# Block 0's turned rows by selection products, with the routing products moved between block 0's up products

## What was changed

Block 0's turned rows are computed on TensorE as products of the normalized rows `ht[t]` with the selection matrix `pick[:, t, 0, :]`, summed over the four token tiles; block 1's rows alone are still gathered by `first`. The counts, first rows, flags, lists and turned gates move behind block 0's up chunks 0, 2 and 3 (`route`), the bias parts from chunks 3 to 6 to chunks 4 to 7. VectorE's and ScalarE's steps are reordered with that. The `keep_busy` products before block 0 are gone. The load of W1 chunk 5, which takes the place of `ht[0]` and `ht[1]`, waits for the selection products, as does that of chunk 3.

```diff
@@ SyncE
-                if t == 2:
-                    sp.wait_ge(h2_stored, 16 * 2)
-                    load_w1(0, 0, RSLOTS + 1)
...
             load_w1(0, 0, RSLOTS)
             sp.wait_ge(h2_stored, 16 * LT)
+            sp.wait_ge(xt_turned, 2)
             load_w1(0, 0, RSLOTS - 1)
+            load_w1(0, 0, RSLOTS + 1)
@@ GpSimd
-            list_tile(1, 0, 2)
+            list_tile(1)
+            list_tile(2)
+            list_tile(3, 0, 2)
             pool.wait_ge(first_ready, 1)
             pool.wait_ge(h2_stored, 16 * LT)
-            gather(firsti[:, 0, 0:1])
-            list_tile(1, 2)
-            list_tile(2)
-            list_tile(3)
+            gather(firsti[:, 1, 0:1])
+            list_tile(3, 2)
             pool.tensor_copy(cur[:, :], firsti[:, 0, :]).then_inc(cur_ready, 1)
-            pool.wait_ge(xt_turned, 2)
-            pool.wait_ge(gathered, 16)
-            gather(firsti[:, 1, 0:1])
@@ ScalarE
             x_columns(3, 1)
+            hi_e(0, 0)
             gate_exp(3)
-            hi_e(0, 0)
             hi_e(0, 1)
...
+            x_high(0)
             hi_e(0, 2)
-            x_high(0)
             hi_e(0, 3)
             act.wait_ge(b2_scaled, 1)
@@ VectorE
             pick_rows(2)
+            place(2)
+            choose(3)
             shift_rows(3)
-            choose(3)
-            gates_of(3)
             pick_rows(3)
-
-            dve.wait_ge(route_step, 1)
...
             lo_e(0, 0)
...
             x_low(0)
-            for j in range(1, KH):
-                lo_e(0, j)
+            lo_e(0, 1)
+            lo_e(0, 2)
+            gates_of(3)
+            place(3)
+            dve.wait_ge(route_step, 1)
+            V.tensor_scalar(small[0:96, 0:1], ps[0:96, 0, 0:1], cst[0:96, C_THR:C_THR + 1], None,
+                            ALU.is_gt).then_inc(flag_ready, 1)
+            dve.wait_ge(route_step, 2)
...
+            V.tensor_tensor(firsti[:, :, 0:1], pad[:, 2:4].unsqueeze(2), ps[:, 1, 1:8:4].unsqueeze(2),
+                            ALU.add).then_inc(first_ready, 1)
+            dve.wait_ge(b2_loaded, 16)
+            dve.wait_ge(vec2, 80)
+            lo_e(0, 3)
+            V.tensor_tensor(b2, b2, F(A_GFB, D)[0:N_EXPERTS, :], ALU.mult).then_inc(b2_scaled, 1)
+            dve.wait_ge(route_step, 3)
...
             for q in range(2):
                 V.scalar_tensor_tensor(out=bias[q], in0=bias[q].bitcast(F32), scalar=low_rows[:, 0:1],
                                        in1=F(A_BSRC, D)[:, q * COL:(q + 1) * COL], op0=ALU.mult,
                                        op1=ALU.add).then_inc(bias_lo, 1)
+            lo_e(0, KH)
+            dve.wait_ge(route_step, 4)
...
-            for j in range(KH, FIRST):
+            for j in range(KH + 1, FIRST):
                 lo_e(0, j)
@@ TensorE
+            def direct_rows(t, q):
+
+                pe.wait_ge(pick_ready, t + 1)
+                pe.wait_ge(n2_done, t + 1)
+                for c in range(4):
+                    k = 4 * q + c
+                    last = mm(ps[:, q, c * P:(c + 1) * P], ht[t][:, k * P:(k + 1) * P], pick[:, t, 0, :],
+                              t == 0 and c == 0, t == LT - 1 and c == 3, True)
+                if t == LT - 1:
+                    last.then_inc(xt_turned, 1)
...
             places(2)
             turn_rows(3, 1)
-            keep_busy(2)
+            pe.wait_ge(route_ready, 1)
+            direct_rows(0, 0)
             logits(3, 1)
-            keep_busy(3)
-            first_rows(2)
+            direct_rows(0, 1)
+            direct_rows(1, 0)
+            direct_rows(1, 1)
             places(3)
-            keep_busy(2)
-            first_rows(3)
...
+            for t in range(2, LT):
+                for q in range(2):
+                    direct_rows(t, q)
+
+            def route(kk):
+                if kk == 0:
+                    pe.wait_ge(xt_lo, 2)
+                    pe.wait_ge(m_ready, 2 * LT)
+                    for t in range(LT):
+                        last = mm(ps[0:96, 0, 0:1], mask3[:, t, :], ones[:, 0:1], t == 0, t == LT - 1)
+                    last.then_inc(route_step, 1)
+                elif kk == 2:
+                    pe.wait_ge(dense_ready, LT)
+                    for t in range(LT):
+                        first_rows(t)
+                    pe.wait_ge(flag_ready, 1)
+                    mm(ps[0:96, 0, 0:1], tri[0:96, 0:96], small[0:96, 0:1], True, True).then_inc(route_step, 1)
+                elif kk == 3:
+                    pe.wait_ge(flag_ready, 2)
...
+                    pe.wait_ge(route_ready, LT)
+                    for t in range(LT):
+                        last = pe.transpose(ps[0:N_EXPERTS, 7, t * P:(t + 1) * P], dense[:, t, 2:2 + N_EXPERTS], ident)
+                    last.then_inc(route_step, 1)
...
-            pe.wait_ge(first_ready, 1)
-            pe.wait_ge(items_ready, 1)
-            keep_busy(3)
-            pe.wait_ge(gathered, 16)
-            turn_x()
-            keep_busy(2)
+            pe.wait_ge(route_ready, LT - 1)
             pe.wait_ge(xt_lo, 1)
 
             def bias_part(kk):
-                t = kk - 3
-                if not 0 <= t < LT:
+                route(kk)
+                t = kk - KH
+                if t < 0:
                     return
...
             up(0, bias_part)
-            pe.wait_ge(gathered, 32)
+            pe.wait_ge(items_ready, 1)
+            pe.wait_ge(first_ready, 1)
+            pe.wait_ge(gathered, 16)
             turn_x()
             turn_act(0)
```

More of the change, by code:

```diff
@@ L896, in next_gather @@
                 pool.wait_ge(xt_turned, i * 2 + 4)
-                pool.wait_ge(gathered, i * 16 + 32)
+                pool.wait_ge(gathered, i * 16 + 16)
                 hold()
@@ L950, in _ @@
             hold()
-            pool.wait_ge(gathered, n_items * 16 + 32)
+            pool.wait_ge(gathered, n_items * 16 + 16)
             hold()
@@ L2101, in _ @@
             pick_rows(2)
+            place(2)
+            choose(3)
             shift_rows(3)
-            choose(3)
-            gates_of(3)
             pick_rows(3)
-            dve.wait_ge(route_step, 1)
[L2108 to L2136, removed]
             lo_e(0, 0)
-            dve.wait_ge(b2_loaded, 16)
-            dve.wait_ge(vec2, 80)
-            V.tensor_tensor(b2, b2, F(A_GFB, D)[0:N_EXPERTS, :], ALU.mult).then_inc(b2_scaled, 1)
             xthi = yhi[:, 0:2, :].rearrange("p a (k n) -> p (a k) n", n=P)
@@ L2195, in _ @@
             x_low(0)
-            for j in range(1, KH):
-                lo_e(0, j)
+            lo_e(0, 1)
[6 more added lines that the diff above has]
+            dve.wait_ge(route_step, 2)
+            firsti = first[:, :, :].bitcast(I32)
+            tl.did(V.tensor_scalar(pad[:, 2:4], ps[:, 1, 0:8:4], pad[:, 1:2], pad[:, 0:1], ALU.mult, ALU.add))
+            tl.did(V.tensor_copy(first[:, 0, 1:2], ps[:, 1, 2:3]))
+            tl.did(V.tensor_copy(first[:, 1, 1:2], ps[:, 1, 7:8]))
+            tl.wait()
+            V.tensor_tensor(firsti[:, :, 0:1], pad[:, 2:4].unsqueeze(2), ps[:, 1, 1:8:4].unsqueeze(2),
[5 more added lines that the diff above has]
+            dve.wait_ge(route_step, 3)
+            tl.did(V.tensor_copy(small[0:96, 1:2], ps[0:96, 0, 0:1]))
+            tl.wait()
+            dve.wait_ge(flag_ready, 1)
+            V.tensor_scalar(small[0:96, 8:8 + OVER + 2], iota[0:96, 0:OVER + 2], small[0:96, 1:2], small[0:96, 0:1],
+                            ALU.is_equal, ALU.mult).then_inc(flag_ready, 1)
             dve.wait_ge(ones_made, 5)
@@ L2203, in _ @@
                                        op1=ALU.add).then_inc(bias_lo, 1)
+            lo_e(0, KH)
+            dve.wait_ge(route_step, 4)
+            for q in range(2):
+                tl.did(V.tensor_copy(items_i[0:1, q * ITEMS:q * ITEMS + N_EXPERTS], iota[0:1, :]))
+                tl.did(V.tensor_copy(items_i[0:1, q * ITEMS + N_EXPERTS:(q + 1) * ITEMS],
+                                     ps[0:1, 0, q * (OVER + 2):(q + 1) * (OVER + 2)]))
+            tl.did(V.tensor_scalar(count_i[0:1, 1:2], ps[0:1, 0, 2 * (OVER + 2):2 * (OVER + 2) + 1], float(N_EXPERTS - 1),
+                                   None, ALU.add))
+            V.tensor_scalar(count_i[0:1, 0:1], ps[0:1, 0, 2 * (OVER + 2):2 * (OVER + 2) + 1], float(N_EXPERTS), None,
+                            ALU.add).then_inc(items_ready, 1)
             dve.wait_ge(gb_hi, 2)
@@ L2757, in _ @@
             turn_rows(3, 0)
-            first_rows(0)
             out_part(3, 1, 1)
-            first_rows(1)
             logits(3, 0)
@@ L2763, in _ @@
             turn_rows(3, 1)
-            keep_busy(2)
+            pe.wait_ge(route_ready, 1)
+            direct_rows(0, 0)
             logits(3, 1)
-            keep_busy(3)
-            first_rows(2)
+            direct_rows(0, 1)
+            direct_rows(1, 0)
+            direct_rows(1, 1)
             places(3)
-            keep_busy(2)
-            first_rows(3)
-            pe.wait_ge(m_ready, 2 * LT)
```

(18 more changed lines are left out.)

## The program it belongs to

```python
def _moe(h, router_w, router_b, w1, b1, w2, b2):
    xt = h.reshape(-1, d)
    logits = (xt @ router_w + router_b).astype(jnp.float32)
    top_val, top_idx = lax.top_k(logits, TOP_K)
    gate = jax.nn.softmax(top_val, axis=-1)
    ...   # pairs sorted by expert, groups padded to 128 rows
    xb = x_pad[row_tok].reshape(n_blocks, MOE_BLOCK, d)

    def expert_block(args):
        xblk, e = args
        hh = xblk @ w1[e] + b1[e]
        glu = jnp.minimum(hh[:, :D_FF], SWIGLU_LIMIT)
        lin = jnp.clip(hh[:, D_FF:], -SWIGLU_LIMIT, SWIGLU_LIMIT)
        act = glu * jax.nn.sigmoid(SWIGLU_ALPHA * glu) * (lin + 1.0)
        return act @ w2[e] + b2[e]
    yb = lax.map(expert_block, (xb, block_e)).reshape(rows, d)
    y = jax.ops.segment_sum(yb * row_gate[:, None].astype(yb.dtype), row_tok, num_segments=t + 1)[:t]
```

## Where the time went without the edit

| | before |
|---|---|
| time, median of 3 (lowest to highest) | 2274.47 us (2274.46 to 2274.99) |
| the profiled execution's own time | 2275.2 us |
| its span in the profile | 2273.4 us |
| PE busy / PEld busy | 98% / 80% |
| DVE / ACT / POOL busy | 78% / 54% / 17% |
| granted TensorE clock, mean | 0.998 |
| chain that ended last | PE 95%; DMA, DVE, POOL, issue, ACT 1% each |

### Its profile

One profiled execution on the slowest core, in us unless ns is written; L12 is line 12 of the kernel. 1 busy time (PEld: TensorE's weight loads), 2 busy tenths in 40 slices (PEclk: granted clock), 3 DMA queues, 4 the chain that ended last, 5 costly groups with the idle time before them and its releaser, 6 DMA issues.

```text
span 2273.4 us, 30491 instructions
## 1 busy us (share of the span) xinstructions
PE 2236.3 (98%) x10681; PEld 1829.3 (80%) x10681; DVE 1767.7 (78%) x1652; ACT 1238.2 (54%) x1154; POOL 378.3 (17%) x328
## 2 busy tenths in 40 slices
PE   7999999999999999999999999999999999999997
PEld 3888888888887887888788888888888888888886
DVE  6756665555656676757899999999999999999996
ACT  6322132222225524632777777777777777777774
POOL 3000000000221131101512121121112121212112
PEclk9999999999999999999999999999999999999999
DMA  8322323131321121246899999999999999999994
GB/s 301 121 93 93 103 83 130 59 135 57 103 93 38 38 75 38 59 149 224 314 358 371 373 366 382 382 372 362 386 364 373 371 364 383 377 368 380 378 370 168
DMA packets 135513, 542.93 MB, mean 239 GB/s; under 512 B 16131, under 2 KB 24467, under 8 KB 101390
## 3 DMA queue, kind: packets, MB, share of 16 engines
q1 hardware_dynamic: 123192, 516.30, 60.0%
q0 software_dynamic: 11952, 21.44, 4.0%
q10 hardware_dynamic: 296, 4.21, 0.5%
HBM read 533.79 MB, written 26.38 MB: 246 GB/s over the span
## 4 chain that ended last, share of the span: by engine, by line
PE 95%; DMA 1%; DVE 1%; POOL 1%; issue 1%; ACT 1%; POOLq 0%; SPq 0%; DVEq 0%; ACTq 0%
PE ps L2239 90%; PE ps L2795 1%; PE ps L2807 1%; PE ps L2586 1%; DMA ar<-h_d,ar 1%; POOL list_d L858 1%; DMA ar<-in_ctx 0%; PE ps L2531 0%; PE ps L2477 0%; DMA ar<-in_diff_lambda 0%; PE ps L2351 0%; DVE nmx L1846 0%; ACT hhi L1001 0%; PE ps L2684 0%; PE ps L2604 0%
## 5 line engine op out<-in xcount | busy, mean ns | idle before, releaser
L2239 PE MATMUL ps<-whi,yhi 128*128 128x512 f32 x1072 | 346.5, 393 | 0.1
L2239 PE MATMUL ps<-hhi,yhi 128*128 128x512 f32 x1072 | 342.6, 389 | 0.0
L2063 DVE TENSOR_TENSOR hlo<-raw,hhi 128x2048 fp32r<-128x2048 f32 x132 | 302.5, 2293 | 47.1 <-ACT hhi L1308 47.1
L1308 ACT ACTIVATE whi<-raw 128x2048 fp32r<-128x2048 f32 x132 | 253.4, 1920 | 99.1 <-PE ps L2239 99.1
L2063 DVE TENSOR_TENSOR wlo<-raw,whi 128x2048 fp32r<-128x2048 f32 x132 | 298.9, 2285 | 3.6 <-ACT whi L1308 2.0
L1308 ACT ACTIVATE hhi<-raw 128x2048 fp32r<-128x2048 f32 x132 | 253.1, 1918 | 76.3 <-PE ps L2239 76.3
L1421 DVE TENSOR_TENSOR wlo<-raw,whi 128x2048 fp32r<-128x2048 f32 x56 | 128.2, 2289 | 159.4 <-ACT whi L970 159.4
L2239 PEld LDWEIGHTS ps<-whi,yhi 128*128 128x128 f32 x1072 | 201.2, 188 | 53.9 <-issue 12.1
L2239 PEld LDWEIGHTS ps<-hhi,yhi 128*128 128x128 f32 x1072 | 201.2, 188 | 41.8
L2239 PE MATMUL ps<-whi,hhi 128*128 128x512 f32 x592 | 233.3, 394 | 0.0
L2239 PE MATMUL ps<-whi,hlo 128*128 128x512 f32 x592 | 230.9, 390 | 0.0
(11 more groups left out here) (354 smaller groups left out, 4251.8 us busy)
## 6 DMA issues: line engine op xcount, KB each, us to landing
raw<-in_exp_w SPq DMA_DIRECT2D x264, 1024.0 KB, 7.9
ar<-in_exp_w SPq DMA_DIRECT2D x132, 1024.0 KB, 7.8
raw<-in_w_in SPq DMA_DIRECT2D x44, 1024.0 KB, 5.1
raw<-in_w_mod SPq DMA_DIRECT2D x22, 1024.0 KB, 6.2
raw<-in_w_br_ret SPq DMA_DIRECT2D x8, 1024.0 KB, 5.2
ar<-in_x SPq DMA_DIRECT2D x8, 512.0 KB, 7.3
raw<-in_w_br_diff SPq DMA_DIRECT2D x4, 1024.0 KB, 5.1
raw<-in_w_out SPq DMA_DIRECT2D x4, 1024.0 KB, 9.9
```

What stands on the lines that cost most here:

```text
L1308: act.activation(e_whi[j % ESPL], e_raw[s], ACT.Copy).then_inc(e_hi, 1)
L2063: V.tensor_tensor(e_wlo[j % ESPL], e_raw[s], e_whi[j % ESPL].bitcast(F32), ALU.subtract).then_inc(e_lo, 1)
L2239: return pe.matmul(out, lhsT, rhs, start=start, stop=stop, skip_group_check=skip)
```

## Expected

TensorE was taken to bound the kernel, so a later block 1 start moves the end. -5.8 + 3.7 + 2.8 + 4.3 + 0.6 + 1.3 = +6.9, taken as 6.5: 2281.0 us, range 2276.5 to 2285.

## On the chip

New time over old: 1.0048, so close to no change.

| | before | after |
|---|---|---|
| time, median (lowest to highest) | 2274.47 us (2273.8 to 2274.99, 5 runs) | 2285.91 us (2284.63 to 2286.95, 5 runs) |
| ratio, after to before | | 1.0048, 95% interval 1.0037 to 1.006 |
| the profiled execution: its time / its span | 2275.2 / 2273.4 us | 2286.82 / 2285.0 us |
| PE busy | 2236.3 us | 2240.6 us |
| granted TensorE clock, mean | 0.998 | 0.994 |

The kernel became slower by 11.4 us. Block 1 starts 12.1 us later, and what follows takes as long as before to within half a microsecond, so all of it lies ahead of block 1.

The account below looks back on a forecast made before the run.

Parts of the forecast that it names:

- the two large waits: In block 0's up products, TensorE idle 2.8 us before chunk 3 and 5.4 us before chunk 4.
- block 0's first product earlier: Ahead of block 0, selection products replace the gather, so its first product starts near 1081.2, not 1087.0: -5.8 us.
- routing products between chunks: Between block 0's up chunks, the routing products now stand on TensorE: about +3.7 us.
- wait before chunk 3: VectorE waits for first-row products behind chunk 2, then makes the rows and chunk 3's residual: 2.8 us of stall.
- wait before chunk 4, less the old 1.11 us: ScalarE waits for turned gates, then two copies, whi and wlo follow: 5.4 us stall where 1.11 stood, +4.3.
- chunk 5's wait and the end of block 0: Chunk 5 waits 0.6 us for VectorE's late small work; table load and Silu follow chunk 7, 1.3 us net.
- a risk on the high side: A long idle stretch may cost TensorE its granted clock, 1.00 before; no size was given.
- the strongest way to a gain: Routing steps finish early, chunks 3 and 4 don't wait; only -5.8 + 3.7 and old 1.1 us waits remain: near 2271.

Follow-up runs that it names:

- the variant that started at 1081.15 us: Kernel after, with ScalarE's high part of W1 chunk 4 made before it waits for the scaled b2 and the turned gates: 2278.92 us, ratio 1.0020.

## Review

### Why the prediction was right in direction and too small in size

Forecast were 2281.0 us and a range of 2276.5 to 2285; measured were 2285.91 us, above the range. The direction and the two large waits were right, the size wasn't: 6.5 us were forecast, 11.4 measured. What failed is that the fall of TensorE's clock behind the waits stood in the sum at zero.

The main cause of the slowdown is the order of the steps around block 0's chunks 3 and 4. VectorE waited for TensorE's first-row products behind chunk 2 before it made chunk 3's residual, and ScalarE waited for the turned gates behind chunk 3 before it made chunk 4's high part. TensorE stood still for 2.84 and 5.55 us, and then ran chunk 3, the bias products and most of chunk 4 at half clock. With just these two conversions made ahead of those waits, the time fell from 2285.9 to 2275.2 us, ratio 1.0004 (0.9995 to 1.0014) to the kernel before, with all the added products in place. With the waits left but filled with spare products the kernel took 2282.1 us, ratio 1.0031 where the changed kernel has 1.0048: the clock is worth about 3.9 us of the 11.4. That size is rough, as the intervals of the two ratios overlap; in the two traces block 1 starts 4.6 us apart.

The terms of the forecast against the two traces, which give block 1's start 12.1 us later:

| term | forecast | traces |
|---|---|---|
| block 0's first product earlier | -5.8 | -4.65 (1087.10 to 1082.45) |
| routing products between chunks | +3.7 | +3.5 |
| wait before chunk 3 | +2.8 | +2.8 (2.84 idle) |
| chunk 3 itself | 0 | +2.7 (5.42 instead of 2.72) |
| wait before chunk 4, less the old 1.11 us | +4.3 | +4.4 (5.55 idle) |
| bias products and chunk 4 | 0 | +1.8 (5.33 instead of 3.56) |
| chunk 5's wait and the end of block 0 | +1.9 | +1.5 (none before chunk 5) |
| sum | +6.9 (taken: 6.5) | +12.1 |

- The gain. Block 0's turned rows were forecast from the last pick (the last tile's selection matrix), the 0.23 to 0.25 us of a selection product, and the conversions. The products took 0.24 us. The start in the kernel before, read as 1087.0 us, is 1087.10 in the trace. The new start was forecast at 1081.2 us and came at 1082.45. In four variants of the changed kernel with the same steps up to there the clock stayed up, and block 0 started at 1081.1, 1081.15, 1081.25 and 1081.8 us. The 1.25 us are the stretch from 1071 to 1075 us at half clock in this trace. That the variants meet the forecast time is partly luck, for the forecast's own figures don't give 1081.2. From a last pick at 1078.6 us, VectorE's 2.25 and 0.64 us end at 1081.5, and 16 products of 0.24 us behind that pick would alone end at 1082.4. In the trace of the variant that started at 1081.15 us the pick was ready at 1078.0, and only the eight products of the last tile had to follow it.
- The waits before chunks 3 and 4. They were read from the order of the steps, and the durations of a high part (1.92 us), a residual (2.25 us) and the copies (1.2 us): 2.8 and 5.4 us, measured 2.84 and 5.55. The 0.6 us forecast before chunk 5 did not appear in the changed kernel, whose chunk 4 ran slowly; with the two waits filled and the clock up, chunk 5 waited 0.60 us. The page "TensorE: Matmul & The Clock Gate" of the Trainium skill, section "Architectural detail: the array is 16× 32×32, not 1× 128×128", calls ACT and DVE "strict FIFO". The trace agrees: ScalarE sat idle for 6.66 and 3.06 us ahead of the scaled `b2` and of the turned gates, with chunk 4's conversion behind them in its order and depending on neither; moved forward, it ran right behind chunk 3's.
- The step that failed is the clock. It was named only as a risk on the high side ("a long idle stretch may cost TensorE its granted clock, which was 1.00 here") and entered the sum at zero. In the trace it measured 1.25 + 2.7 + 1.8 = 5.7 us: the late start, chunk 3, and the bias products with chunk 4. With the waits filled, 4.6 us of that came back, among other reasons because chunk 5 then waited 0.60 us; and that kernel was about 7 us slower than the kernel before (ratio 1.0031), close to the 6.5 us forecast without the clock. The forecast had two idle stretches of 2.8 and 5.4 us in it and had taken away the spare products that the kernel before put between its routing steps; the granted clock of a stretch is a term of the sum as soon as the sum contains a wait. In the trace it fell to 0.50 behind both, and stayed at 1.00 behind both when they were filled.
- On this the Trainium skill, in "TensorE: Matmul & The Clock Gate", section "HAM oscillation — how this bites in real kernels", describes a kernel whose waits for transfers between groups of products let the clock fall back, so that each group begins at the slow rate. The traces agree for the waits of 2.84 and 5.55 us, with products of 512 columns at 0.63 us behind them and 0.39 us at full clock; behind waits of 0.9 to 2.6 us they show both outcomes.
- The forecast named as the strongest way to a gain that the conversions get through early enough for chunks 3 and 4 not to wait, which would end near 2271 us. With both conversions moved the kernel took 2275.2 us. Waits of 2.0 us before chunk 4 and 0.6 us before chunk 5 remain, and so do the table load and Silu behind chunk 7, with TensorE idle 1.7 us for the activations, and the 3.5 us of routing products. In that trace block 1 starts 1.4 us later than in the kernel before, so the gain that the earlier start was to bring is used up even then.

### What to carry to other kernels

Work moved into the gaps of a pipelined loop isn't paid for by its own duration (0.6 to 2 us each here), but by what waits for it in the order of the converting engines: follow each wait to the next chunk's conversion behind it, and put that conversion first if it doesn't depend on the result. When a forecast has a wait of TensorE in it, price the products behind it at half clock too (4.5 us on top of 8.4 us of waits here), and put the high end of the range there. Before taking away one chain (a gather), look for the next that ends just ahead of its use. Here that was GpSimd's reading back of the lists, behind which it makes block 1's selection of the bias row: in the kernel before this was made at 1117.13 us and used at 1118.0. In two kernels that had the selection products but kept the routing ahead of block 0, it slipped and cost 5.2 and 2.7 us of wait. And before a difference of 1 or 2 us between two traces is given to an edit, look at the granted clock in places that the edit doesn't touch: the kernel's last 48 products took 12.8 or 11.2 us.

### What the runs showed of the hardware

- A short wait doesn't decide on the clock by itself. The same wait of 0.94 us before TensorE's products at 1071 us was followed by half clock in the trace of the changed kernel (0.50 from 1072 to 1074) and by 1.00 in the traces of four variants that are alike up to there. A wait of 1.96 us before chunk 4 left the clock at 1.00 in one kernel, one of 1.59 us in another was followed by 0.60. At the kernel's end, a wait of 2.61 us was followed by 0.50 in the kernel before, and one of 2.59 us by 1.00 in the kernel with chunk 3's residual moved. Behind the waits of 2.84 us and of 5.2 to 5.7 us it fell in every trace that had them. The Trainium skill, in "TensorE: Matmul & The Clock Gate", section "Part 1: The HAM clock gate (the "warmup" mystery)", says of the products at a kernel's start that the number of slow ones is "run-variable"; the traces show the like in the middle and at the end of a kernel.
- GpSimd's indirect list writes, 1336 ns on average in the kernel after, held the engine for 7.64 and 8.53 us once each in the two kernels that had the selection products and kept the routing ahead of block 0; why just these two writes, the runs don't tell.
